# The low parts of woven weight slabs on VectorE in place of GpSimd, and 64-row products in alternating halves

**Profile.** One profiled execution on the slowest core, in us unless ns is written; L12 is line 12 of the kernel. 1 busy time (PEld: TensorE's weight loads), 2 busy tenths in 40 slices (PEclk: granted clock), 3 DMA queues, 4 the chain that ended last, 5 costly groups with the idle time before them and its releaser, 6 DMA issues. The chain is left out here.

```text
span 4462.1 us, 58395 instructions
## 1 busy us (share of the span) xinstructions
PE 3881.6 (87%) x24692; PEld 3426.4 (77%) x24692; DVE 2094.1 (47%) x2118; ACT 1695.6 (38%) x1540; POOL 1647.4 (37%) x649
## 2 busy tenths in 40 slices
PE   6787888889999997887888979999996978989987
PEld 6676877778888886776777868888885877878776
DVE  4534543455454555633643255554455432344454
ACT  3402433344443443411543334444343324544433
POOL 0322555379992000321554449994000024440000
PEclk9898998999999998998899989999998979999998
DMA  4411333367775553411333447776552633335443
GB/s 159 132 48 55 102 122 116 130 201 232 237 237 166 184 184 126 136 52 43 104 106 116 165 137 239 238 241 197 160 180 95 203 111 98 114 107 180 162 149 113
DMA packets 379713, 655.58 MB, mean 147 GB/s; under 512 B 13792, under 2 KB 191856, under 8 KB 378384
## 3 DMA queue, kind: packets, MB, share of 16 engines
q1 hardware_dynamic: 364624, 598.50, 41.9%
q0 software_dynamic: 14912, 54.53, 3.6%
HBM read 645.63 MB, written 6.29 MB: 146 GB/s over the span
## 5 line engine op out<-in xcount | busy, mean ns | idle before, releaser
L212 PE MATMUL ps<-x_parts,w_hi 128*128 128x512 f32 x6160 | 2199.0, 401 | 172.5 <-ACTq L397 114.3
L213 PE MATMUL ps<-x_parts,w_lo 128*128 128x256 f32 x6160 | 1741.2, 283 | 0.0
L183 ACT ACTIVATE w_hi<-weight_ring 128x2048 fp32r<-128x2048 f32 (+1 forms) x564 | 1065.7, 1890 | 1723.7 <-PE ps L213 1125.0
L212 PEld LDWEIGHTS ps<-x_parts,w_hi 128*128 128x128 f32 x6160 | 1170.9, 190 | 470.9 <-issue 108.5
L191 DVE TENSOR_TENSOR w_lo<-weight_ring,w_hi 128x2048 fp32r<-128x2048 f32 x392 | 952.6, 2430 | 1113.8 <-ACT w_hi L183 1113.8
L191 POOL TENSOR_TENSOR w_lo<-weight_ring,w_hi 128x2048 fp32r<-128x2048 f32 (+1 forms) x172 | 790.3, 4598 | 1691.5 <-ACT w_hi L183 1691.5
L213 PEld LDWEIGHTS ps<-x_parts,w_lo 128*128 128x128 f32 x6160 | 1179.7, 192 | 0.0
L510 PE MATMUL ps<-x_parts,w_hi 128*128 128x256 f32 x2592 | 792.3, 306 | 130.4 <-POOL w_lo L191 67.2
L511 PE MATMUL ps<-x_parts,w_hi 128*128 128x256 f32 x2592 | 754.7, 291 | 0.0
L512 PE MATMUL ps<-x_parts,w_lo 128*128 128x256 f32 x2592 | 752.8, 290 | 0.0
L510 PEld LDWEIGHTS ps<-x_parts,w_hi 128*128 128x128 f32 x2592 | 518.7, 200 | 163.1 <-POOL w_lo L191 83.0
(11 more groups left out here) (386 smaller groups left out, 2769.2 us busy)
## 6 DMA issues: line engine op xcount, KB each, us to landing
weight_ring<-in_w_in SPq DMA_DIRECT2D x212, 1024.0 KB, 5.2
weight_ring<-in_w_ffn_gate SPq DMA_DIRECT2D x88, 1024.0 KB, 5.3
weight_ring<-in_w_ffn_up SPq DMA_DIRECT2D x88, 1024.0 KB, 5.4
weight_ring<-in_w_ffn_down SPq DMA_DIRECT2D x88, 1024.0 KB, 5.6
spare<-in_w_ada POOLq DMA_DIRECT2D x96, 512.0 KB, 5.2
weight_ring<-in_w_out SPq DMA_DIRECT2D x32, 768.0 KB, 4.6
weight_ring<-in_w_out SPq DMA_DIRECT2D x24, 1024.0 KB, 5.1
weight_ring<-in_w_br_a SPq DMA_DIRECT2D x8, 1024.0 KB, 5.0
```

Source lines behind the costliest of these rows:

```text
L183: core.nc.scalar.activation(core.w_hi[:, g % 2, at], core.ring[:, (self.start + g) % RING, at], ACT.Copy)\
L212: mm(out, hi, core.x_parts[:, x, :, :].rearrange("p a t -> p (a t)"), start=first, stop=False)
L213: return mm(out[:, 0:T], lo, core.x_hi[:, x, :], start=False, stop=last)
```

**Timings so far.**

- median of 3 runs: 4463.32 us (4458.55 to 4469.31)
- profiled execution: 4464.4 us, span 4462.1 us
- TensorE busy: 3881.6 us (87%)
- VectorE busy: 2094.1 us (47%)
- ScalarE busy: 1695.6 us (38%)
- GpSimd busy: 1647.4 us (37%)
- woven stretch of layer 1, 130 to 836 us: TensorE busy: 584.39 of 706 us

**Task.**

```python
for l in range(DEPTH):                       # DEPTH = 2
    u = rms_norm(h, norm_pre_mix[l])
    p = (u @ w_in[l]).astype(jnp.float32)
    p_ret, p_hgrn, p_ml, p_rw = split_cols(p, GROUP_COLS)
    o_ret = retention_group(p_ret)
    o_hgrn = hgrn2_group(p_hgrn, lower_bounds[l], hgrn_norm_w[l])
    o_ml = mlstm_group(p_ml, ...)
    o_rw, v_first = rwkv7_group(p_rw, v_first, ...)
    mixed = jnp.concatenate([o_ret, o_hgrn, o_ml, o_rw], axis=-1) @ w_out[l]
    h = h + rms_norm(mixed, norm_post_mix[l])
    u = rms_norm(h, norm_pre_ffn[l])
    ffn = (jax.nn.silu(u @ w_ffn_gate[l]) * (u @ w_ffn_up[l])) @ w_ffn_down[l]
    h = h + rms_norm(ffn, norm_post_ffn[l])
# second block: proj = h @ w_in; two attentions; x + gate * rms_norm(merged @ w_out)
```

**Change tried.**

`Woven.pool` becomes `Woven.dve`: the same low parts are issued on VectorE, by calls put between the stage's own VectorE instructions; GpSimd's blocks go. In the retention and mLSTM stages the loop over 8 heads becomes a loop over 4 pairs of heads, with the products of the two heads of a pair taking turns, and pieces are planned by pair (8 in place of 2 x 4). In the attention the order of the products of a unit changes in the same way.

```diff
-    def pool(self, pool, step):
-        ops = self.core.nc.gpsimd
-        if self.begins("pool"):
+    def dve(self, dve, step):
+        if self.begins("dve"):
             for g in range(self.first_split, 2):
-                self.low(pool, g, ops=ops)
-        for n in self.take("pool", step):
+                self.low(dve, g)
+        for n in self.take("dve", step):
             g, c, part = self.pieces[n]
             if self.ends_slab(g, c, part):
                 if g + 2 < self.n_slabs:
-                    self.low(pool, g + 2, ops=ops)
+                    self.low(dve, g + 2)
                 elif g + 2 == self.n_slabs and self.after is not None:
-                    self.after.low(pool, 0, ops=ops)
+                    self.after.low(dve, 0)
...
 # head_norm_stage, VectorE
+            weave.dve(dve, 0)
             dve.wait_ge(*sums.at(1))
...
             nc.vector.tensor_tensor(dst, o, gate, ALU.mult)
+            weave.dve(dve, 1)
...
+def by_halves():
+    return [(hh, slice(HD * hh, HD * hh + HD)) for hh in range(2)]
+
+def decayed_products(pe, m, j, k, q, bank):
+    for hh, r in by_halves():
+        m.nc.tensor.matmul(m.ps[:, bank + hh, 0:T], k[r, j, 0:P], q[r, j, :], start=True, stop=True)
+    for hh, r in by_halves():
+        mm = m.nc.tensor.matmul(m.ps[:, bank + hh, T:T + P], k[r, j, P:T], q[r, j, P:T], start=True, stop=True)
+    return mm
+
+def weighted_values(pe, m, v, w, out):
+    for hh, r in by_halves():
+        m.nc.tensor.matmul(out[r, 0:T], v(hh, 0), w[:, hh, 0:T], start=True, stop=False)
+    for hh, r in by_halves():
+        mm = m.nc.tensor.matmul(out[r, P:T], v(hh, 1), w[:, hh, T:T + P], start=False, stop=True)
+    return mm
...
 # retention_stage, TensorE (mLSTM likewise)
+            for j in range(GT + 1):
+                if j < GT:
+                    if j:
+                        pe.wait_ge(*weights.at(2 * j))
+                    decayed_products(pe, m, j, k, q, 2).then_inc(*scores.up())
+                if j:
+                    n = j - 1
+                    pe.wait_ge(*weights.at(2 * j))
+                    weighted_values(pe, m, lambda hh, st: vt[:, st, (2 * n + hh) * HD:(2 * n + hh + 1) * HD], pr,
+                                    m.ps[:, n // 2, n % 2 * T:n % 2 * T + T]).then_inc(*o_done.up())
+                if j < GT:
+                    weave.pe(pe, 1 + j)
+            weave.pe(pe, GT + 1)
...
 # retention_stage, VectorE
+            for j in range(GT):
+                weave.dve(dve, j)
+                dve.wait_ge(*scores.at(j + 1))
+                if j:
+                    dve.wait_ge(*o_done.at(j))
+                for hh in range(2):
+                    nc.vector.tensor_tensor(pr[:, hh, :], m.ps[:, 2 + hh, 0:384], decay[:, 2 * j + hh, :], ALU.mult)\
+                        .then_inc(*weights.up())
+            weave.dve(dve, GT + 1)
...
 # hgrn_stage, VectorE (the state-space stage)
                 for at in range(GROUPS - 1):
                     n = GROUPS * j + at
+                    weave.dve(dve, step_of(j, max(at - 1, 0)))
                     dve.wait_ge(*scores.at(n + 1))
...
 # rwkv_solve_stage, VectorE: such a call ahead of each of the ten waits of a pair
+                weave.dve(dve, n + 1)
                 dve.wait_ge(*products.at(n + 2))
                 cp(a2, ps[0])
...
 # attention: scores, then values
-                for x, (q, keys, bank) in enumerate(items):
+                for x in (0, 2, 1, 3):
+                    q, keys, bank = items[x]
...
+                order = [(n, o) for n in range(size) for o in range(len(outs))] if cmp is not None else \
+                    [(n, o) for o in range(len(outs)) for n in range(size)]
...
-MLSTM_SHARES = ([6, 2, 7] + [3] * NH + [2], [2, 64])
-RETENTION_SHARES = ([8] + [4] * NH + [3], [3, 64])
+MLSTM_SHARES = ([6, 2, 7] + [6] * GT + [2], [2, 64])
+RETENTION_SHARES = ([8] + [8] * GT + [3], [3, 64])
```

More of the change, by code:

```diff
@@ L422, in pe @@
         pass
-    act = pool = sp = pe
+    act = dve = sp = pe
 class Woven(Stream):
@@ L456, in begin_weave @@
         self.after = after
-        self.issued = dict(pe=0, act=0, sp=0, pool=0)
-        self.begun = {"act": False, "sp": False, "pool": False}
+        self.issued = dict(pe=0, act=0, sp=0, dve=0)
+        self.begun = {"act": False, "sp": False, "dve": False}
         self.goal, self.planned, self.first_split = [], 0, self.split
@@ L1057, in _ @@
             weave.sp(sp, 1)
-        @block.gpsimd
-        def _(pool):
-            weave.pool(pool, 1)
         @block.scalar
@@ L1139, in _ @@
             tables.start(sp, decay, m.const_dram("ret_decay").rearrange("p (h n) -> p h n", h=NH))
-            weave.sp(sp, NH + 1)
+            weave.sp(sp, GT + 1)
         @block.tensor
@@ L1173, in _ @@
             nc.scalar.activation(vt, m.ps[:, 4:6, :], ACT.Copy).then_inc(*v_ready.up())
-            weave.act(act, NH)
-            act.wait_ge(*o_done.at(NH))
+            weave.act(act, GT)
+            act.wait_ge(*o_done.at(GT))
             nc.scalar.activation(q, m.banks(0, 2).rearrange("p (a b) -> p a b", b=T), ACT.Copy)
-            weave.act(act, NH + 1)
+            weave.act(act, GT + 1)
         @block.vector
@@ L1235, in _ @@
             tables.start(sp, mask, m.const_dram("mlstm_mask"))
-            weave.sp(sp, NH + 3)
+            weave.sp(sp, GT + 3)
         @block.tensor
@@ L1263, in _ @@
             pe.wait_ge(*least.at(1))
[L1264 to L1283, removed]
+            for j in range(GT + 1):
+                if j < GT:
+                    if j:
+                        pe.wait_ge(*weights.at(2 * j))
+                    decayed_products(pe, m, j, k, q, 4).then_inc(*scores.up())
+                if j:
+                    n = j - 1
+                    pe.wait_ge(*weights.at(2 * j))
+                    half = n % 2 * T
+                    weighted_values(pe, m, lambda hh, st: vt[:, st, (2 * n + hh) * HD:(2 * n + hh + 1) * HD], pr,
+                                    m.ps[:, n // 2, half:half + T])
+                    weighted_values(pe, m, lambda hh, st: ones[:, 0:HD], pr, m.ps[:, 2 + n // 2, half:half + T]).then_inc(*o_done.up())
+                if j < GT:
+                    weave.pe(pe, 3 + j)
+            weave.pe(pe, GT + 3)
         @block.scalar
@@ L1299, in _ @@
             nc.scalar.activation(o, o, ACT.Sigmoid)
-            weave.act(act, NH + 2)
-            act.wait_ge(*o_done.at(NH))
+            weave.act(act, GT + 2)
+            act.wait_ge(*o_done.at(GT))
             nc.scalar.activation(acc[:, 0:GT, :], m.banks(2, 2).rearrange("p (a b) -> p a b", b=T), ACT.Abs).then_inc(*den_ready.up())
-            weave.act(act, NH + 3)
+            weave.act(act, GT + 3)
         @block.vector
@@ L1346, in _ @@
             done(dve, nc.vector.tensor_tensor(ex, ex, bcast(mask, NH), ALU.mult), masked)
[L1347 to L1353, removed]
+            for j in range(GT):
+                weave.dve(dve, 2 + j)
+                dve.wait_ge(*scores.at(j + 1))
+                if j:
+                    dve.wait_ge(*o_done.at(j))
+                for hh in range(2):
+                    nc.vector.tensor_tensor(pr[:, hh, :], m.ps[:, 4 + hh, 0:384], ex[:, 2 * j + hh, :], ALU.mult)\
+                        .then_inc(*weights.up())
+            weave.dve(dve, GT + 2)
+            dve.wait_ge(*o_done.at(GT))
             dve.wait_ge(*least.at(1))
@@ L1358, in _ @@
             nc.vector.tensor_tensor(m.flat(P_AT, GT * T), m.banks(0, 2), enm, ALU.mult)
+            weave.dve(dve, GT + 3)
     m.end()
@@ L1395, in _ @@
             weave.sp(sp, HGRN_STEPS - 1)
-        @block.gpsimd
-        def _(pool):
-            weave.pool(pool, HGRN_STEPS - 1)
         @block.tensor
@@ L1540, in damp @@
                 last.then_inc(*damped_ready.up())
+            weave.dve(dve, 2)
             distances(0)
@@ L1547, in _ @@
                 damp(j)
+                weave.dve(dve, step_of(j, 0))
                 if j + 1 < GT:
@@ L1561, in _ @@
                                                       m.ps[:, 2 * (n % 2) + hh, l % 2 * T:l % 2 * T + T].rearrange("p (a t) -> p a t", a=2))                                .then_inc(*picked.up())
+                weave.dve(dve, step_of(j, 4))
+            weave.dve(dve, HGRN_STEPS - 1)
     m.end()
@@ L1606, in _ @@
             weave.sp(sp, 6)
-        @block.gpsimd
-        def _(pool):
-            weave.pool(pool, 6)
         @block.tensor
@@ L1707, in _ @@
             done(dve, nc.vector.tensor_tensor(log_w, cum, log_w, ALU.subtract), cum_ready)
+            weave.dve(dve, 4)
             dve.wait_ge(*root.at(1))
@@ L1726, in _ @@
                 done(dve, nc.vector.tensor_tensor(v, v, t, ALU.add), step)
+            weave.dve(dve, 5)
             dve.wait_ge(*bonus_sum.at(1))
@@ L1736, in _ @@
             nc.vector.tensor_tensor(kk, kk, log_w, ALU.mult)
+            weave.dve(dve, 6)
     m.end()
@@ L1786, in _ @@
             weave.sp(sp, SOLVE_STEPS - 1)
-        @block.gpsimd
```

(49 more changed lines are left out.)

**Estimate beforehand.** The prediction took TensorE's fixed order, waiting for low parts and evacuations, as the limit. From 4463 us it took 60 for waits and 40 for reordered products, and added 45 for unhidden low parts: 4408 us, between 4345 and 4475.

**Outcome.** The kernel now needs 1.6% more time.

The changed kernel takes 4536.02 us (median of 4 runs, 4530.04 to 4546.05) against 4466.32 us of the kernel before (4 runs): a ratio of 1.016, 95% interval 1.0135 to 1.0186. It is slower by about 70 us. The profiled execution took 4530.04 us.

A forecast was written before the change was run, and what follows sets the result against it.

The forecast's parts named there:

- the pairs: Retention, mLSTM, attention: neighbouring half-array products use different halves; half of 77 us goes, -40 us with attention's saving.
- 60 us less waiting of TensorE for low parts: Woven stretches: 2.3 us saved per slab on VectorE removes most of TensorE's 67.2 us of waits, -60 us.
- come a step late and hide behind woven pieces: VectorE's order: most of 172 low parts, 2.29 us each, hide, except in the solve and head norms.
- +45 us for the solve and the head norms: Solve and head norms: low parts on VectorE do not hide there, costing +45 us.
- The way to a slower time that the forecast named: Solve and state-space stages: some 60 low parts delay evacuations by 2.29 us, adding 137 us; about 4530 us, slower 0.19.
- gains of 100 us: The two gains, fewer low-part waits (-60 us) and alternated half-array products (-40 us), kept in the slower case.

**Why the prediction was wrong.**

The main cause: VectorE works in order. The change put the low parts of the weight slabs (a slab less its rounded high part) into that order, each together with its wait for ScalarE's high part: in the RWKV solve and the HGRN stage ahead of work that TensorE needed sooner, in the head norms behind long work of VectorE's own. With all 172 low parts back on GpSimd and everything else as changed, the kernel took 4428.5 us in place of 4536.0: the low parts on VectorE cost 107.5 us. With the same low parts still on VectorE but, in the RWKV solve alone, behind the next evacuation in place of ahead of it, the kernel took 4494.1 us: 41.9 us hung on that one place in the order. For the HGRN stage and the head norms the runs show that VectorE's low parts cost the time and the traces show the waits; another place in the order was not run there.

- Right: the pairs. The forecast was 40 us less from products that take turns between the halves of the array. They alone, with all low parts on GpSimd, gave 4428.5 us against 4463.8: 35 us less by the medians, 28 by the ratio of 0.9937. In the retention and mLSTM stages the 256-column products of half the columns fell from 303 ns to 163 ns each (10.4 us for 64).
- Wrong: 60 us less waiting of TensorE for low parts, on the ground that VectorE makes one in 2.29 us and GpSimd in 4.57. The durations were right, but TensorE's waits for low parts rose from 67.2 to 132.7 us. Twice the speed helps only from the moment that the engine comes to the instruction. In a head norm the low parts stood behind 10 us of normalization, and TensorE idled 7.71 us for them. Nor was this total a measure of the cost: with the solve's low parts one place later in VectorE's order it stayed at 131.9 us, and the kernel was 41.9 us faster. The Trainium skill, GPSIMD Engine Reference, section "Engine selection", says that VectorE should do two-input elementwise work, GpSimd being about half as fast; the trace agrees on the speed (2.29 against 4.57 us), and the time went the other way.
- Wrong, and the step that failed: that most low parts "come a step late and hide behind woven pieces", the pieces of the next projection that stand between a stage's products on TensorE. They do not hide in the stages where TensorE and VectorE hand results to each other. In the solve VectorE idled 2.07 us for a high part and spent 2.29 us on the low part while finished products waited, and TensorE idled 3.81 us. In the HGRN stages TensorE idled 22.2 us, and not at all before, for operands that VectorE prepared behind a low part. The forecast charged +45 us for the solve and the head norms. Against the kernel with the pairs and all low parts on GpSimd they cost 55 and 30 us, and stages that the forecast let go free cost a further 58: HGRN 28, mLSTM 18, RWKV output 12. With low parts on GpSimd in the solve, output and HGRN stages alone the kernel took 4442.2 us, 93.8 less than the changed one; in the head norms alone 4503.5, 32.6 less. The two add up to 126.4 us, more than 107.5: elsewhere VectorE's low parts help, above all in the attention, 12.6 us shorter than with GpSimd's, and in the key compression, 11.5 us shorter. The 18 us of the mLSTM stage were not isolated by a run.
- Left out of the sum: the clock. The granted clock in the solve fell from 0.92 to 0.85 of 2.4 GHz, that is, TensorE ran more of it at the lower of its two levels, 1.2 GHz. The same 920 products kept it busy 8.9 us longer, over a third of the 23.2 us by which the solve of layer 1 grew. The eight products right after the 3.81 us of idling ran at 0.50, that is, at 1.2 GHz, and took 2.08 us in place of 1.16. With the low parts back on GpSimd there the stage's clock was 0.94, with them one place later 0.91.
- The way to a slower time that the forecast named, low parts that delay evacuations in the solve and state-space stages, is what happened. That its 4530 us is 6 us from the 4536.0 measured is partly luck: it had 60 low parts cost 137 us there, and the 44 low parts of the solve, output and HGRN stages cost 93.8; it kept gains of 100 us, and the pairs alone gave 28 to 35. Slower had been given a chance of 0.19. Where both engines have a fixed order, that chance could be read from the program: the call for the low part stands between two evacuations, and the high part that it waits for starts only when TensorE has finished the slab.

The Trainium skill, Perfetto Trace Analysis, section "Tensor Engine Instruction (MATMUL, LD_WEIGHTS)", says in an aside that ScalarE, VectorE and GpSimd are strict FIFOs. The trace agrees: a copy that TensorE waited for in the solve began at 239.43 us, right behind a low part, though its own input had been ready since 236.35 us, 3.08 us earlier.

One gain was in no forecast. Key compression got 11.6 us shorter, and that comes from the low parts on VectorE: with the pairs and all low parts on GpSimd it took 68.1 us, as before (68.2), and 56.6 with them on VectorE. Its 128 small products (128x60) kept TensorE busy 7.3 + 7.3 us at a granted clock of 1.00, in place of 13.9 + 13.9 us at 0.50. Before, TensorE had idled 10.2 us just ahead of them; after, it idled 15.8 us for a late low part, and the woven products that had waited for it ran just ahead of the small ones. That this order raised the clock is likely, but no run varies it alone.

**What to carry to other kernels.**

Work given to an engine that runs in order costs its duration and its wait, at the place where it stands; before moving a helper's work to a faster engine, look at what stands right behind it there and who waits for that. Place such work behind the next result that another engine needs, as far as its own deadline allows, and leave it on the slower engine where a long chain stands ahead of it. Products that fill half the array gained here (28 to 35 us) from being issued in turns between the halves.

**What the runs showed of the hardware.**

GpSimd's low parts hold up some VectorE instructions for as long as they run, and the change relieved that. Before the change, on VectorE in the HGRN stage:

```profile
479.26 4.32 DVE L1538 TENSOR_TENSOR arena<-arena 128x128 f32<-128x128 f32 x1
483.50 0.28 DVE L1539 TENSOR_TENSOR arena<-arena,h 128x128 f32<-128x128 f32 x1
483.70 0.28 DVE L1538 TENSOR_TENSOR arena<-arena 128x128 f32<-128x128 f32 x1
```

and on GpSimd:

```profile
478.82 4.62 POOL L191 TENSOR_TENSOR w_lo<-weight_ring,w_hi 128x2048 fp32r<-128x2048 f32 x1 [8.42 <-ACT w_hi L183]
```

A product of two tiles that takes 0.28 us took 4.32 us; it ended at 483.58, 0.14 us after GpSimd's low part (483.44). Four small scalings of a head norm took 5.38 us beside a low part on GpSimd, and 1.14 us after the change. The Trainium skill, SBUF — State Buffer, section "Who interferes with whom", says that a VectorE instruction with two inputs in SBUF and a GpSimd instruction that reads SBUF contend, and that the contention for the ports they share is an exclusive lock; the trace agrees.

The sum is large. The 172 low parts added 376.6 us to VectorE's low parts (952.6 to 1329.2 us; the forecast's 394 us took all of them at full width), but VectorE's busy time rose by only 225.3 us (2094.1 to 2319.4): its other instructions took some 151 us less. With the pairs and all low parts on GpSimd its busy time was 2098.5 us again. So GpSimd's low parts were not free for VectorE, and the kernel was faster with them all the same.
